# Last down projection with tokens stationary, residual by token rows, and the final norm per token

**Profiler page.** How to read it: one execution, slowest core, us unless ns; L and a number is a source line. 1 busy time by engine, 2 the same in 40 slices (tenths; PEclk the granted TensorE clock), 3 DMA queues, 4 the chain that set the end, 5 groups by cost and what they waited for, 6 DMA issues and landing times.

```text
span 1974.6 us, 29022 instructions
## 1 busy us (share of the span) xinstructions
PE 1942.9 (98%) x10024; PEld 1649.4 (84%) x10024; DVE 1262.6 (64%) x2048; ACT 795.4 (40%) x1083; POOL 72.7 (4%) x142
## 2 busy tenths in 40 slices
PE   7999999999999999999999999999999998999998
PEld 2888888888888888888888888888888897999998
DVE  3667576676665466667566675755757678575555
ACT  2422222345554323532222353223224576456444
POOL 0000000000000000000000000000100000000000
PEclk9999999999999999999999999999999999999999
DMA  7345445433223243345454534444544333545554
GB/s 311 107 150 190 139 162 177 158 105 111 71 69 112 87 139 121 111 139 202 138 160 168 161 96 151 169 160 141 205 140 129 99 105 105 178 149 182 183 184 154
DMA packets 78664, 287.39 MB, mean 146 GB/s; under 512 B 8768, under 2 KB 10048, under 8 KB 77824
## 3 DMA queue, kind: packets, MB, share of 16 engines
q1 hardware_dynamic: 58912, 212.89, 32.5%
q0 software_dynamic: 19392, 73.34, 11.4%
q10 hardware_dynamic: 288, 0.18, 0.0%
HBM read 285.34 MB, written 1.05 MB: 145 GB/s over the span
## 4 chain that ended last, share of the span: by engine, by line
PE 92%; DVE 3%; DMA 2%; issue 1%; ACT 1%; ACTq 0%; DVEq 0%; SPq 0%
PE bank L333 26%; PE bank L334 26%; PE bank L335 26%; DMA raw<-weights 2%; PE bank L689 1%; PE bank L496 1%; PE bank L556 1%; PE bank L550 1%; PE bank L551 1%; ACT w_hi L712 1%; DVE S L1186 1%; PE bank L633 1%; PE bank L361 1%; PE bank L417 1%; PE bank L411 0%
## 5 line engine op out<-in xcount | busy, mean ns | idle before, releaser
L333 PE MATMUL bank<-u_hi,w_hi 128*128 128x512 f32 (+1 forms) x1824 | 664.0, 364 | 0.4 <-DVE w_lo L980 0.4
L334 PE MATMUL bank<-u_lo,w_hi 128*128 128x512 f32 (+1 forms) x1824 | 654.7, 359 | 0.0
L335 PE MATMUL bank<-u_hi,w_lo 128*128 128x512 f32 (+1 forms) x1824 | 654.6, 359 | 0.0
L980 DVE TENSOR_TENSOR w_lo<-raw,w_hi 128x1024 fp32r<-128x1024 f32 x384 | 469.1, 1223 | 245.8 <-ACT w_hi L712 216.5
L712 ACT ACTIVATE w_hi<-raw 128x1024 fp32r<-128x1024 f32 x384 | 405.1, 1056 | 435.1 <-DMA raw<-weights 434.4
L333 PEld LDWEIGHTS bank<-u_hi,w_hi 128*128 128x128 f32 x1824 | 344.5, 189 | 51.5 <-DVE w_lo L980 1.0
L335 PEld LDWEIGHTS bank<-u_hi,w_lo 128*128 128x128 f32 x1824 | 344.3, 189 | 51.3
L334 PEld LDWEIGHTS bank<-u_lo,w_hi 128*128 128x128 f32 x1824 | 344.6, 189 | 50.3 <-issue 0.7
L333 PE MATMUL bank<-hid_hi,w_hi 128*128 128x512 f32 (+1 forms) x832 | 299.1, 360 | 0.7 <-DVE w_lo L980 0.5
L991 DVE SCALAR_TENSOR_TENSOR junk<-ada_raw,silu_c 128x1024 bf16<-128x1024 f32 x256 | 298.2, 1220 | 0.5 <-DVE junk L991 0.5
L335 PE MATMUL bank<-hid_hi,w_lo 128*128 128x512 f32 (+1 forms) x832 | 298.2, 358 | 0.0
(11 more groups left out here) (162 smaller groups left out, 1504.5 us busy)
## 6 DMA issues: line engine op xcount, KB each, us to landing
raw<-weights SPq DMA_DIRECT2D x384, 512.0 KB, 3.5
ada_raw<-adaw POOLq DMA_DIRECT2D x128, 512.0 KB, 4.3
start_w<-weights SPq DMA_DIRECT2D x8, 1024.0 KB, 12.5
box<-box POOLq DMA_DIRECT2D x4, 1024.0 KB, 8.0
h<-resid SPq DMA_DIRECT2D x1, 2048.0 KB, 19.5
silu_c<-c POOLq DMA_DIRECT2D x1, 1024.0 KB, 5.2
out<-sig_a SPq DMA_DIRECT2D x8, 128.0 KB, 2.0
poolw<-poolw POOLq DMA_DIRECT2D x2, 256.0 KB, 10.0
```

The source lines that it names most:

```text
L333: pe.matmul(ps, w_hi[:, slot, k, :], hi(k), start=first, stop=False)
L334: pe.matmul(ps, w_hi[:, slot, k, :], lo(k), start=False, stop=False)
L335: mm = pe.matmul(ps, w_lo[:, slot, k, :], hi(k), start=False, stop=last)
L980: dve.tensor_tensor(view(w_lo, (j % RING) * UNIT, [1, UNIT]), raw[:, j % RING, :], view(w_hi, (j % RING) * UNIT, [1, UNIT]).bitcast(F32), ...
```

**Starting point.**

| what | us |
|---|---|
| median of 3 runs (lowest, highest) | 1978.68 (1976.43, 1982.38) |
| the profiled execution, its span | 1976.28, 1974.6 |
| TensorE busy over the span | 1942.9 (98%) |
| norm ahead of the last feed-forward | about 1766 to 1771.2 |
| last feed-forward | 1771.2 to 1964.6 |
| granted TensorE clock from 1771.2 to 1966 | 1.00 |
| DMA from 1820 to 1880, from 1880 to 1948 | 184, 180 GB/s |
| DMA from 1966 to the end | 122 GB/s |
| TensorE's wait at 1955.49 for w_lo | 0.45 |
| TensorE's wait at 1947.95 for hid_lo | 0.28 |

**Task.**

```python
def ffn_half(h, mod, k0, norm_w, wg, wu, wd):
    u = modulate(rmsnorm(h, norm_w), mod[:, k0, None], mod[:, k0 + 1, None])
    y = (jax.nn.silu(u @ wg) * (u @ wu)) @ wd
    return h + 0.5 * mod[:, k0 + 2, None] * y
...
        h = ffn_half(h, mod_lat, 6, norm_w[l, 2], ffn_wg[l, 1], ffn_wu[l, 1], ffn_wd[l, 1])
...
    return rmsnorm(h, final_norm_w)
```

**Change tried.** The last down projection uses units laid out in rows of 512 output columns: the hidden tile of 128 tokens is stationary and 512 weight columns move, and the sums of all three parts stay in four PSUM banks. The residual is turned into token rows by multiplies with the identity in the norm ahead of that feed-forward, in the place of keep_busy, and ScalarE copies it out. The gate row is turned by TensorE as well, stored to device memory and read back to all partitions by GpSimd's queue, which also loads the final norm's weights. The final norm sums squares along the free dimension by ScalarE's accumulate and scales per token on ScalarE and VectorE; four stores of 256 KB replace eight of 128 KB. The number of units falls by two.

```diff
+LAST_UNITS = 2 * NF + NF
+N_UNITS = START + NLAYER * LAYER_UNITS - FFN_UNITS + LAST_UNITS
...
+            for t in range(2):
+                sp.wait_ge(s_fin_v, t + 1)
+                sp.dma_start(out[:, t, 512:D], out_tok[:, t, 512:D]).then_inc(s_out, 16)
+            sp.wait_ge(s_out, 16 * 4)
...
+            pool.wait_ge(s_grow, 1)
+            pool.dma_start(gate_dram[:, :], head_t[0:ND, 0, 0:P]).then_inc(s_gd, 16)
+            pool.wait_ge(s_gd, 16)
+            pool.wait_ge(s_used, ffn_base(NLAYER - 1, 1))
+            pool.dma_start(gate_rows[:], gate_dram.rearrange("d p -> (d p)").partition_broadcast(P)
+                           ).then_inc(s_frows, 16)
+            pool.dma_start(fin_rows[:], fin_in.partition_broadcast(P)).then_inc(s_frows, 16)
...
-                if n == 0:
+                if n in (0, LAST_NORM):
                     return
                 for _ in range(count):
                     pe.matmul(bank[3][:, 0:P], ones[:], ident[:], start=True, stop=True)
+            def residual_rows(n, first, last):
+                if n != LAST_NORM:
+                    return
+                if first == 0:
+                    pe.wait_ge(s_gf, 1)
+                    pe.matmul(bank[0][0:ND, 0:P], lb_e[:, 0, 0:ND], ident[:], start=True, stop=True
+                              ).then_inc(s_tr, 1)
+                for m in range(first, last):
+                    b, d = ROW_BANK[m // 4], m % 4
+                    t, half_of = m // 4 % 2, m // 8
+                    mm = pe.matmul(bank[b][:, d * P:(d + 1) * P], h[:, 4 * half_of + d, t * P:(t + 1) * P], ident[:],
+                                   start=True, stop=True)
+                    if d == 3:
+                        mm.then_inc(s_tr, 1)
             def norm_total(n):
@@ -370,6 +419,7 @@
                                   ones[:, 0:1], start=(t == 0), stop=False, skip_group_check=True)
                 keep_busy(n, KEEP_BUSY[0])
+                residual_rows(n, 0, 5)
                 for s in range(nstream):
                     pe.wait_ge(s_sq, sq_count(n) + ND + s)
                     for t in range(2):
@@ -380,12 +430,13 @@
                     start_columns()
                 keep_busy(n, KEEP_BUSY[1])
+                residual_rows(n, 5, 9)
                 for s in range(nstream):
                     pe.wait_ge(s_diag, stream_count(n) + s + 1)
                     pe.matmul(bank[5 + 2 * s][:, 0:TOK], ones[:], view(diag, s * TOK, [1, TOK]), start=True, stop=True
                               ).then_inc(s_bc, 1)
-                if n < 3 * NLAYER:
-                    keep_busy(n, KEEP_BUSY[2])
+                keep_busy(n, KEEP_BUSY[2])
+                residual_rows(n, 9, 16)
...
+            def down_rows(part, n, base, hid):
+                if part == 0:
+                    pe.wait_ge(s_htok, 4)
+                last_part = part == len(PARTS) - 1
+                for u in range(n):
+                    half_of, j = u // (n // 2), u % (n // 2)
+                    pe.wait_ge(s_lo, base + u + 1 - START)
+                    cells = [(kk, t) for kk in range(2) for t in range(2)]
+                    if last_part and u == n - 1:
+                        cells = [(kk, t) for t in range(2) for kk in range(2)]
+                    for kk, t in cells:
+                        f = 2 * j + kk
+                        if half_of == 0 and t == 0:
+                            pe.wait_ge(s_hid_lo, hid + f + 1)
+                        ps = bank[4 + 2 * half_of + t]
+                        ts = slice(t * P, (t + 1) * P)
+                        wh = view(w_hi, u % RING * UNIT + kk * 512, [1, 512])
+                        wl = view(w_lo, u % RING * UNIT + kk * 512, [1, 512])
+                        pe.matmul(ps[:], hid_hi[:, f, ts], wh, start=(part == 0 and f == 0), stop=False,
+                                  skip_group_check=True)
+                        pe.matmul(ps[:], hid_hi[:, f, ts], wl, start=False, stop=False, skip_group_check=True)
+                        mm = pe.matmul(ps[:], hid_lo[:, f, ts], wh, start=False, stop=(last_part and f == n - 1),
+                                       skip_group_check=True)
+                        if last_part and u == n - 1 and t == 0 and kk == 1:
+                            mm.then_inc(s_down, 1)
+                    mm.then_inc(s_used, 1)
...
+            def rows_out(n):
+                act.wait_ge(s_tr, n + 2)
+                act.activation(h_tok[:, n % 2, 512 * (n // 2):512 * (n // 2) + 512], bank[ROW_BANK[n]][:], ACT.Copy
+                               ).then_inc(s_htok, 1)
+            def norm(n):
                 nt = norm_tok(n)
                 for s in streams(nt):
                     act.wait_ge(s_ssq, stream_count(n) + s + 1)
                     act.activation(r_cols[:, 0, 2 * s:2 * s + 2], bank[4 + 2 * s][:, 0:2], ACT.Sqrt, bias=eps_c[:],
                                    scale=1.0 / D).then_inc(s_std, 1)
-                if not to_u:
-                    return
+                if n == LAST_NORM:
+                    act.wait_ge(s_tr, 1)
+                    act.activation(head_t[0:ND, 0, 0:P], bank[0][0:ND, 0:P], ACT.Copy).then_inc(s_grow, 1)
+                    rows_out(0)
+                    rows_out(1)
...
+                if n == LAST_NORM:
+                    rows_out(2)
...
-                    with act.Fori(0, n // 2) as i:
+                    def pair(i, base=base, hid=hid):
                         for b in range(2):
                             split_next(base, i, 2 * b + AHEAD)
+                            if last_ffn and part == 0 and b == 0 and isinstance(i, int):
+                                rows_out(3)
                             act.wait_ge(s_used, i * 4 + (base + 2 * b + 2))
                             act.activation(silu_t[:, b, 0:nt], bank[2 * b][:, 0:nt], ACT.Silu).then_inc(s_silu, 1)
                             act.wait_ge(s_up_free, i * 2 + (hid + b + 3))
                             act.activation(hid_hi[:, bass.ds(i * 2 + b, 1), 0:nt].rearrange("p a n -> p (a n)"),
                                            hid_t[:, b, 0:nt], ACT.Copy).then_inc(s_hid_hi, 1)
                             split_next(base, i, 2 * b + AHEAD + 1)
+                    peeled = int(last_ffn and part == 0)
+                    if peeled:
+                        pair(0)
+                    with act.Fori(peeled, n // 2) as i:
+                        pair(i)
                     base += 2 * n
                     hid += n
                     rounds = ND // 4
-                    if last_ffn and part == len(PARTS) - 1:
-                        rounds -= 1
                     to_norm = part == len(PARTS) - 1
+                    if last_ffn and to_norm:
+                        load_sqrt()
+                        for j in range(n - AHEAD):
+                            split_next(base, None, j + AHEAD)
+                        return
                     res = res_count(layer, which) + part * ND
...
+            def scaled_rows(t):
+                act.wait_ge(s_fw, t + 1)
+                act.wait_ge(s_frec, t + 1)
+                act.activation(out_tok[:, t, 0:512], out_tok[:, t, 0:512], ACT.Copy, scale=r_cols[:, 1, 2 + t:3 + t]
+                               ).then_inc(s_fin_a, 1)
+                act.wait_ge(s_fin_a, t + 1)
+                act.dma_start(out[:, t, 0:512], out_tok[:, t, 0:512]).then_inc(s_out, 16)
+            for n in range(4):
+                t, half_of = n % 2, n // 2
+                act.wait_ge(s_fh, n + 1)
+                act.activation(junk[:, t, 512 * half_of:512 * half_of + 512],
+                               h_tok[:, t, 512 * half_of:512 * half_of + 512], ACT.Square,
+                               accum_out=r_cols[:, 0, n:n + 1]).then_inc(s_fsq, 1)
+                act.wait_ge(s_fsq, n + 1)
+                if half_of:
+                    act.wait_ge(s_fb, t + 1)
+                    act.activation(r_cols[:, 1, 2 + t:3 + t], r_cols[:, 0, n:n + 1], ACT.Sqrt,
+                                   bias=r_cols[:, 1, t:t + 1], scale=1.0 / D).then_inc(s_fstd, 1)
+                else:
+                    act.activation(r_cols[:, 1, t:t + 1], r_cols[:, 0, n:n + 1], ACT.Identity, bias=eps_c[:],
+                                   scale=1.0 / D).then_inc(s_fb, 1)
+            for t in range(2):
+                scaled_rows(t)
...
-                if not to_u:
-                    dve.wait_ge(s_bc, stream_count(n) + 1)
-                    for d in range(ND):
-                        dve.scalar_tensor_tensor(out=sig_a[:, d, 0:nt], in0=h[:, d, 0:nt],
-                                                 scalar=cols[:, C_FIN + d:C_FIN + d + 1], in1=bank[5][:, 0:nt],
-                                                 op0=ALU.mult, op1=ALU.mult).then_inc(s_fin, 1)
-                    return
...
+            def final_residual(n):
+                t, half_of = n % 2, n // 2
+                at_n = slice(512 * half_of, 512 * half_of + 512)
```

(128 more changed lines are left out.)

1 line of the change is left out of this document (removed).

**After the run.**

| | before | after |
|---|---|---|
| median of 7 runs each, us | 1976.43 | 1971.64 |
| lowest, highest | 1975.40, 1982.38 | 1966.87, 1972.42 |
| the profiled execution, its span | 1976.28, 1974.6 | 1972.28, 1970.6 |

The account below looks back on a forecast made before the run. TensorE was taken to bound the kernel where the change acts, VectorE and ScalarE having slack. 3.5 + 0.7 + 2.7 - 0.4 = 6.5 us less gave 1972.2, shaded to 1972.7 us; range 1968.5 to 1978.

Parts of the forecast that it names:

- Pace of the multiplies: Last down projection: 528 multiplies of 256 columns, 63.4 us, become 264 of 512, 59.8 us; 3.5 us less.
- Waits in the down projection: Third part of the last down projection: small waits of 0.45 and 0.28 us should go, 0.7 us less.
- The end: From the last multiply's end to the span's end: 10.0 us becomes an estimated 7.3 us, saving 2.7 us.
- The norm ahead of it: Norm before the last feed-forward: 17 turning multiplies replace ten idle ones and push it by some 0.4 us.
- ScalarE's copies against its table load: Before the first silu: two late copies add 1.2 us, peeling should drop a 1.28 us table load; nothing on balance.
- Shading for waits not seen: Whole kernel: the forecast time was raised from 1972.2 to 1972.7 us for waits not seen.
- The way to the other side: Start of last layer: 1 MB broadcasts and ScalarE's copies starve the weight ring, 8 us, giving 1981 us; slower 0.08.

**Why the prediction was right, and which terms were off.**

**The main cause.** The kernel became 7.3 us faster by the ratio (0.9963, interval 0.9951 to 0.9975; 4.9 to 9.7 us), and 8.0 us by the two traces from the norm ahead of the last feed-forward to the end (208.63 to 200.65 us). Three things make it, by the lengths of the stages: multiplies of 512 columns in the last down projection (3.5 us), an end that no longer goes through TensorE and eight store issues (2.7 us), and waits in the third down phase that are gone (1.4 us). The rest of the 8.0 us is 0.35 us more in the norm and 0.62 us less in the first gate and up stage, which isn't shown to be the change's. The prediction said 6.5 us from the same three, less 0.4 for the norm, and took off half a microsecond for waits not seen: 1972.7 us, against a measured 1971.64. That these lie so close is in part luck. The prediction started from 1978.68, the median of the first 3 runs, which is 2.25 us above the one measured beside the change, and its gain of 6.0 us was smaller than the 7.3 of the ratio and the 8.0 of the traces; and the measured median of after comes from the higher of that kernel's two groups of times (see the last paragraph of this part).

**Pace of the multiplies: right, 3.5 us.** The prediction took 0.120 us a multiply of 256 columns and 0.227 of 512 from the starts in the trace, so that 528 narrow ones cost 3.5 us more than 264 wide ones. The first two down phases shrank from 23.04 to 21.79 us each, and the third has 16.12 us of multiplies where its narrow ones alone need 17.16. With the new kernel's multiplies cut back to 256 columns and all else left, the three phases took 23.04, 23.04 and 17.16 us again and the whole kernel gained only 4.5 us over before (ratio 0.9977, 0.9967 to 0.9987). The two starts give the rule of this case: 256 more columns cost 106.7 ns, which is 0.417 ns a column, the 2.4 GHz level, and 13 ns that a multiply costs at both widths. Other widths were not measured. The Trainium skill, "TensorE: Matmul & The Clock Gate", section "Back-to-back issue gap", gives N/2.4 + 2.5 ns for an isolated multiply, 109.2 and 215.8 ns here; an estimate from that page would be 0.7 us for the change of width. The trace differs from it (120.0 and 226.7 ns) and the measurement decides.

**Waits in the down projection: direction right, size off.** The prediction expected two waits to go, of 0.45 and 0.28 us, together 0.7. The third down phase lost 1.43 us beyond its multiplies (18.59 less 17.16), and all of it is gone after. The step that failed is reading only the time that the trace puts down to a releaser: around each such wait the distance between starts grew by more (0.61 and 0.44 us, and 0.1 at the next multiply), and one late start of 0.09 us and its successor's 0.10 have no releaser shown. The waits come from units of 18 multiplies, 2.16 us, in the old third part: with the old kernel's parts in the order 6, 8, 8 the loss moved to the first part, where the short units then were (1.80 us), and the third had none, though it kept its squares and residuals. They are not the width's either: with narrow multiplies in the new layout they are also gone. There every unit lasts 2.88 us, in the new kernel 2.72. Which trait of the new layout removes them, the longer units or hidden tiles that are needed pair by pair, was not separated in it.

**The end: the total right, its make-up wrong.** The prediction read the old end as scaling until 1971.55 and one store of 3.05 us behind it, and put the gain on two engines that scale side by side. The total came out as told, 2.7 us (10.30 to 7.58 from the start of the last multiply). But with half of the old scalings left out the end did not move (10.40 us): the eight stores were issued one by one on one queue, 0.48 us each, 3.83 in all, beside 3.22 us of scaling, and the queue was the later of the two. With the old stores on two queues the end took 9.41 us; with half the scalings on top 9.24, as the stores then needed 2.5 to 2.8 us to land instead of 2.0. So of the 2.72 us, the first store issue comes 1.69 us sooner after the last multiply (4.54 to 2.85; the sum over channels, the diagonal and the broadcast by TensorE are gone), the time from the first issue to the last is 1.57 us shorter (3.83 to 2.26; four stores on two queues), and from the last issue to the end it takes 0.54 us more (1.93 to 2.47; a store has twice the bytes, and two queues issue; the two were not separated). This is read from the two timelines; no run took out the part of TensorE alone. The forecast of the new end met its total by offset as well: two scalings on ScalarE and one issue were put at 1.4 us, but its two scalings and two issues run one after the other and took 2.3 (1965.85 to 1968.13), while the last store, put at 3.2, took 2.5 to the end.

**The norm ahead of it: right between these two traces.** 0.4 us more was expected for 17 turning multiplies in place of ten idle ones; 0.35 was measured (5.26 to 5.61 us). But in four of the six kernels that keep the old norm TensorE's clock fell to 1.2 GHz in it for 3.4 us, and it took 5.97 to 6.23 us, more than the new one. So in other executions the term may have the other sign.

**ScalarE's copies against its table load: nothing on balance, and not settled finer.** The prediction set two late copies on ScalarE against one table load that goes when the first loop round is taken out of its loop (peeled). Two copies of 0.58 us were added and a table load of 1.28 us ahead of ScalarE's first split of weights in this stage was dropped, with six more behind it (one of eight is left). The stage took 47.76 us before and 47.14 after. But three kernels with the old code in that stage took 47.16 to 47.26, so the 0.6 us isn't shown to be the change's. The old kernel with only that round peeled took 46.81 in its one execution.

**Shading for waits not seen: wrong way.** The sum of 6.5 us was cut to 6.0. What it had not seen, another 0.7 us of waits that went, added to the gain.

**The way to the other side** was that broadcasts of 1 MB and the copies would starve the weight ring, 8 us. The ring went at 170 GB/s from 1766 to 1790 us (132 before), and the one wait there for a split was 0.32 us against 0.39. It did not happen: the two broadcasts ran from 1775.4 to 1780.8, and no load of weights was in flight between 1772.9 and 1782.1, as in the kernel before between 1769.0 and 1777.9.

**What the prediction had no term for** is the start of the program. The first 3 runs of before had a median of 1978.68 us, the 7 beside the change 1976.43; the times fall into two groups whose means are some 4 to 5 us apart (after: 1966.87 to 1967.73 and 1971.64 to 1972.42; before, in the 13 runs beside the experiments: 1975.03 to 1977.76 and 1980.36 to 1980.68). In the eight traces TensorE's clock is at 1.2 GHz for 10.2 us or for 17.1 us, somewhere between 39 and 57 us from the start, in code that the change leaves alone. The five with the short stretch reach the first silu of a hidden tile 63.9 to 64.7 us after the start, the three with the long one 67.9 to 68.2. The profile of before is one of the first, that of after one of the second. That this stretch makes the two groups is likely but not shown, as only one execution of each kernel has a trace; the new kernel with narrow multiplies had the short stretch at 1973.86 us, above six of its other runs (1971.61 to 1972.48). Counted from the norm, where that start has no part, the difference is the 8.0 us of the changed region.

**What to carry to other kernels.**

Take the cost of a multiply from the distance between starts at two widths: here 13 ns are the same at 256 and 512 columns, so the same columns in half as many multiplies gain 6%. In a ring of weights compare the time of the ring's other units with load plus split, for the shortest unit; a wait that the trace shows as 0.45 us cost 0.7 here. And at the end of a kernel look at the store queue's own row beside the engine's: halving the engine's work there gave nothing while eight issues stood on one queue.

**What the runs showed of the hardware.**

The clock's low stretch at the start had two lengths, 10.2 and 17.1 us, in code that is alike in all eight kernels. Each began while TensorE was in the small multiplies of the start columns, right behind the short sums of squares, and went on through a wait (4.1 us without a start); the clock was back 2.9 us after the dense multiplies had begun in the trace of before (47.97 to 50.82) and 5.4 us after in that of after (50.88 to 56.30). It covers 21 to 25 records of multiplies in the five short cases and 51 in the three long ones. Four of the six kernels that keep the old norm ahead of the last feed-forward (the peeled one, the one with parts 6, 8, 8, and both with two queues) also showed 3.4 us at 1.2 GHz in that norm, and their norm took 5.97 to 6.23 us instead of 5.26 to 5.34; neither of the two with the turning multiplies did (5.60 and 5.61). Whether those multiplies keep the clock up, or two executions are too few to see the fall, is open. The Trainium skill, "TensorE: Matmul & The Clock Gate", section "What's actually happening", says that the number of multiplies that run at the low level varies from run to run of one kernel; these traces, each of another kernel with the same start, go with it, by the counts above.

Stores of 128 KB that are issued on two queues close behind each other (eight in 1.90 us) landed in 2.5 to 2.8 us instead of 2.0 (eight in 3.83 us on one queue, or in 3.09 us on two). Four of 256 KB in 2.26 us took 2.4. An issue of such a store took 0.48 us of SyncE's queue when nothing kept it waiting.
